# A three-model-block kernel on one core: the first attention stage in one-tile slots that also hold the first layer's memory keys and values

### Which function is being tuned?

```python
# first stage: differential attention
h = rms_norm(x, a_norm)
att = diff_attention(h, a_w_qkv, q_gain, k_gain, lam..., a_sub_gain, ...)   # rope, softmax(1) - lambda*softmax(2), rms
x = x + att @ a_w_o
x = x + squared_relu_mlp(x, ...)
...
# second block, layer l (of 2)
p = h @ w_in[l]                      # conv, retention q k v g, spatial gate z, 3 x 1024 gates
merged = g_a * conv(...) @ w_a_out + g_b * (silu(g) * retention(q, k, v)) @ w_b_out + g_c * spatial(...) @ w_c_out
x = x + merged @ w_o[l]
mm = rmsnorm(mem, norm_mem[l])       # depends on nothing but the input mem
k, v = mm @ xa_k[l], mm @ xa_v[l]
x = x + softmax(q @ k.T) @ v @ xa_o[l]
```

### What was edited?

The first stage becomes 24 slots of one weight tile each: twelve tiles of query, key and value weights, eight tiles of memory keys and values of layer 0, four of the output projection. After each slot's tile, `a_slot` does what is due of either unit's attention; unit 0 begins at slot 6 and unit 1 at slot 11. The memory's keys are computed already transposed. Keys and values are stored to DRAM and loaded back in layer 0, where their eight tiles are gone. In both layers the steps of retention stand one gate chunk earlier, and in layer 0 the transposes of the spatial gate and of retention stand in the last gate chunk.

```diff
+        def mem_tiles(l):
+            for nm in ("xa_k_2", "xa_v_2"):
+                for c in (0, 512): chunk_tiles(a[nm][l], c)
...
+        mem_tiles(0)
+        halves_tiles(a["a_w_o"][0])
...
+            if l:
+                mem_tiles(l)
...
+        A_FROM = (6, 11)
+        A_UNITS, A_MEM, A_OUT = 12, 20, 24
...
             # TensorE
+            def a_slot(n):
+                if n == A_UNITS - 1:
+                    turned_at["mem"] = c.tu
+                    turn(memr[:, :, 0:D // 2], 4, lambda g: [("mem scaled",)])
+                for i in range(NA):
+                    s = n - A_FROM[i]
+                    if s == 0:
+                        uq[i] = turned_at["q", i] = c.tu
+                        unit_turn(i, 0)
+                    if s == 1:
+                        uk[i] = turned_at["k", i] = c.tu
+                        unit_turn(i, 1)
+                    if 2 <= s <= 5:
+                        scores(i, s - 2)
+                    if 4 <= s <= 7:
+                        up[(i, s - 4)] = turned_at["p", i, s - 4] = c.tu
+                        turn_p(i, s - 4)
+                    if 5 <= s <= 8:
+                        av(i, s - 5)
+                if n in (A_FROM[0] + 11, A_MEM + 1):
+                    i = 0 if n < A_MEM else 1
+                    turned_at["o", i] = c.tu
+                    turn(nat[:, :, i * 512:i * 512 + 512], 4, lambda g: [("o", i, t) for t in range(T)])
...
-            for i in range(NA):
-                unit(i, i - 1 if i else None, hT[0], hT[0], tx[0])
-            drain_unit(NA - 1, 0, 1)
+            for n in range(A_UNITS):
...
+                tile(hT[0], 4 * (n % 2), ACCB, n % 2 == 0, n % 2 == 1, tx[0] if n < 6 else None, free)
+                c.ch += n % 2
+                a_slot(n)
+            for n in range(2):
+                up_chunk(turned_at["mem"] if n == 0 else None, mem_rest if n == 0 else None, a_slot, A_UNITS + 2 * n)
+            for n in range(A_UNITS + 4, A_MEM):
...
+                a_slot(n)
...
+            tile(hT[1], 0, ACCB, True, False, turned_at["o", 0], lambda t, half: ("acc free", ch - 1, t))
+            a_slot(A_MEM)
+            pe.wait_ge(*at("exp", NA - 1, 3))
+            tile(hT[1], 0, SCB, True, False)
+            a_slot(A_MEM + 1)
+            tile(hT[1], 4, ACCB, False, True, turned_at["o", 1] - 2)
+            c.ch += 1
+            tile(hT[1], 4, SCB, False, True, None, None, None, lambda: x_half(1, 0))
...
             # TensorE, the layers of the second block
+                for s in range(2):
+                    pe.wait_ge(*at("ret rope", l, T - 1))
...
                 for gi in range(6):
+                    if gi < 5:
+                        chunk(hT[0])
+                    elif l:
+                        chunk(hT[0], hooks=(None, lambda: mem_half(0)))
+                    else:
+                        chunk(hT[0], hooks=(sgn_turn, on_turn))
                     if gi == 0:
...
+                        ret_scores(0)
                     if gi == 1:
-                        ret_scores(0)
-                    if gi == 2:
                         ret_av(0)
                         ret_scores(1)
+                    if gi == 2:
+                        ret_av(1)
...
-                chunk(hT[0], tn[0], 0, 4, early=lambda: mem_half(1))
-                tile(hT[0], 4, ACCB, False, True, tn[1] - 2, None, on_turn, sgn_turn)
...
+                if l:
+                    chunk(hT[0], tn[0], 0, 4, early=lambda: mem_half(1))
...
+                if l == 0:
+                    pe.wait_ge(*at("mem back"))
                 xa_scores(0)
...
             # VectorE
-            for i in range(NA):
-                unit(i, i - 1 if i else None)
-            drain_unit(NA - 1, lambda k: gcol("sub", 0))
-            rest_to_x(1, lambda k: gcol("sub", 0))
+            for n in range(A_OUT):
+                for i in range(NA):
+                    if 0 <= n - A_FROM[i] - 4 < 4:
+                        combine_a(i, n - A_FROM[i] - 4)
...
+                tick()
+                for i in range(NA):
+                    if 0 <= n - A_FROM[i] - 2 < 4:
+                        maxes(i, n - A_FROM[i] - 2)
+                if n < A_UNITS and n % 6 in (1, 3):
+                    heads_rms(n // 6, n % 6 // 2)
...
+                    if n == A_FROM[i] + 9:
+                        norm_o(i)
...
             # GpSimd
+                    pool.dma_start(mem_keys, kms.rearrange("p k s -> p (k s)")).then_inc(*mark("mem_stored", None, 16))
...
+                    pool.dma_start(kmf, mem_keys).then_inc(*mark("mem_back", None, 16))
+                    pool.dma_start(vmf, mem_values).then_inc(*mark("mem_back", ("mem back",), 16))
```

More of the change, by code:

```diff
@@ L152, in build @@
         ACCB = [[ACC], [ACC + 1]]
+        SCB = [[SC], [SC + 1]]
         rows, grow = [], {}
@@ L185, in mlp_tiles, with halves_tiles @@
                     wide_tile(a["m_w_down"][l], 4 * (j - 1)); wide_tile(a["m_w_down"][l], 4 * (j - 1) + 2)
+        def mem_tiles(l):
+            for nm in ("xa_k_2", "xa_v_2"):
+                for c in (0, 512): chunk_tiles(a[nm][l], c)
+        def halves_tiles(w):
+            for k0 in (0, 4):
+                for n0 in (0, 512):
+                    tiles.append((4, 512, [(kxn(w, k0, 4, n0, 512), 0, 512)]))
         for u in units[:2]:
             for w, c in unit_weights(u): chunk_tiles(w, c)
-        for c in (0, 512): chunk_tiles(a["a_w_o"][0], c)
+        mem_tiles(0)
+        halves_tiles(a["a_w_o"][0])
         mlp_tiles(0)
@@ L309, in score_banks, with prob @@
         def score_banks(i, p):
-            return ACC if i in LAST and p % 2 else SC
+            return ACC if i == NU - 1 and p % 2 else SC
         def late_turns(i):
             return i is not None and units[i][0] == "a"
-        def probs(i, p):
-            return pr_odd if i in LAST and p % 2 else pr
+        def prob(i, p, h):
+            if units[i][0] == "a" and p % 2:
+                return prT[h][:, 1, :]
+            return (pr_odd if i in LAST and p % 2 else pr)[:, h, :]
+        A_FROM = (6, 11)
+        A_UNITS, A_MEM, A_OUT = 12, 20, 24
+        turned_at = {}
         @block.sync
@@ L437, in scores @@
                 bank = score_banks(i, p)
-                if i in LAST and p:
+                if i == NU - 1 and p:
                     for t in range(T):
@@ L465, in turn_p @@
                     pe.wait_ge(*at("a", i, p))
-                    transposes([probs(i, p)[:, 0, j * P:(j + 1) * P] for j in range(3)])
+                    transposes([prob(i, p, 0)[:, j * P:(j + 1) * P] for j in range(3)])
                 else:
@@ L469, in turn_p @@
                     for h in range(2):
-                        transposes([probs(i, p)[:, h, j * P:(j + 1) * P] for j in range(3)])
+                        transposes([prob(i, p, h)[:, j * P:(j + 1) * P] for j in range(3)])
             def av(i, p):
@@ L560, in drain_unit, with up_chunk @@
                 chunk(hT[1], late=lambda: x_half(v, 0))
-            def up_chunk(v, early=None):
+            def up_chunk(turned=None, early=None, slot=None, n=0):
                 ch = c.ch
@@ L588, in up_chunk @@
                     c.m += 1
-                c.ch += 1
+                    if k0 == 4:
+                        c.ch += 1
+                    if slot is not None:
+                        slot(n + k0 // 4)
             def mlp(v):
                 G = FF // 512
-                up_chunk(v, lambda: x_half(v, 1))
+                up_chunk(tx[v], lambda: x_half(v, 1))
                 for j in range(1, G + 1):
                     if j < G:
-                        up_chunk(v)
+                        up_chunk()
                     for i in range(2):
@@ L612, in _ @@
             x_half(0, 1)
-            for i in range(NA):
-                unit(i, i - 1 if i else None, hT[0], hT[0], tx[0])
-            drain_unit(NA - 1, 0, 1)
+            for n in range(A_UNITS):
+                ch = c.ch
+                free = (lambda t, half: ("acc free", ch - 1, t)) if ch and n % 2 == 0 else None
+                tile(hT[0], 4 * (n % 2), ACCB, n % 2 == 0, n % 2 == 1, tx[0] if n < 6 else None, free)
[4 more added lines that the diff above has]
+            for n in range(A_UNITS + 4, A_MEM):
+                ch = c.ch
+                free = (lambda t, half: ("acc free", ch - 1, t)) if n % 2 == 0 else None
+                tile(hT[0], 4 * (n % 2), ACCB, n % 2 == 0, n % 2 == 1, None, free)
+                c.ch += n % 2
+                a_slot(n)
+            ch = c.ch
+            tile(hT[1], 0, ACCB, True, False, turned_at["o", 0], lambda t, half: ("acc free", ch - 1, t))
[4 more added lines that the diff above has]
+            tile(hT[1], 4, ACCB, False, True, turned_at["o", 1] - 2)
+            c.ch += 1
+            tile(hT[1], 4, SCB, False, True, None, None, None, lambda: x_half(1, 0))
+            turned_at["A end"], turned_at["A chunks"] = c.tu, c.ch
             mlp(1)
@@ L704, in _ @@
```

(213 more changed lines are left out.)

59 lines of the change are left out of this document (36 added, 23 removed).

### Where does the old version spend its time?

One profiled execution on the slowest core, in us unless ns is written; L12 is line 12 of the kernel. 1 busy time (PEld: TensorE's weight loads), 2 busy tenths in 40 slices (PEclk: granted clock), 3 DMA queues, 4 the chain that ended last, 5 costly groups with the idle time before them and its releaser, 6 DMA issues.

```text
span 1867.2 us, 23188 instructions
## 1 busy us (share of the span) xinstructions
PE 1783.1 (95%) x9282; PEld 1497.2 (80%) x9282; DVE 1111.0 (60%) x1473; ACT 926.1 (50%) x1202; POOL 281.4 (15%) x209
## 2 busy tenths in 40 slices
PE   7778999979999999999999999999999999999997
PEld 5557999868887779998888887888888888888886
DVE  6676655666666656555476474655565667546554
ACT  5354444545655555444564545544455454554442
POOL 2620000066678610000200000000012000000000
PEclk9889999989999999999999999999999999999999
DMA  7223555443433425555754543555665544535561
GB/s 256 91 90 105 192 195 185 159 148 124 135 118 131 136 68 196 188 180 177 241 188 160 177 161 113 177 184 186 196 207 181 174 169 158 180 110 195 188 194 68
DMA packets 158746, 302.64 MB, mean 162 GB/s; under 512 B 5467, under 2 KB 52960, under 8 KB 158640
## 3 DMA queue, kind: packets, MB, share of 16 engines
q1 hardware_dynamic: 157520, 297.16, 47.9%
q0 software_dynamic: 1120, 4.00, 0.8%
HBM read 300.09 MB, written 1.05 MB: 161 GB/s over the span
## 4 chain that ended last, share of the span: by engine, by line
PE 81%; DVE 10%; ACT 4%; POOL 2%; issue 2%; DMA 0%; SPq 0%; DVEq 0%; ACTq 0%; POOLq 0%
PE ps L389 21%; PE ps L391 21%; PE ps L390 21%; PE ps L359 4%; PE ps L581 3%; PE ps L583 3%; PE ps L582 3%; DVE wlo L1217 3%; ACT whi L806 2%; ACT work L886 1%; DVE mx L1298 1%; PE ps L455 1%; PE ps L770 1%; POOL work L1800 1%; DVE st L1283 1%
## 5 line engine op out<-in xcount | busy, mean ns | idle before, releaser
L1217 DVE TENSOR_TENSOR wlo<-raw,whi 128x2048 fp32r<-128x2048 f32 x280 | 657.2, 2352 | 498.5 <-ACT whi L806 498.2
L389 PE MATMUL ps<-whi,hT_hi 128*128 128x512 f32 (+1 forms) x2000 | 794.3, 397 | 8.4 <-DVE wlo L1217 3.8
L391 PE MATMUL ps<-whi,hT_lo 128*128 128x512 f32 (+1 forms) x2000 | 779.4, 390 | 0.0
L390 PE MATMUL ps<-wlo,hT_hi 128*128 128x512 f32 (+1 forms) x2000 | 778.4, 389 | 0.0
L806 ACT ACTIVATE whi<-raw 128x2048 fp32r<-128x2048 f32 x280 | 535.7, 1914 | 387.8 <-PE ps L391 332.0
L389 PEld LDWEIGHTS ps<-whi,hT_hi 128*128 128x128 f32 x2000 | 378.3, 189 | 90.4 <-issue 11.1
L391 PEld LDWEIGHTS ps<-whi,hT_lo 128*128 128x128 f32 x2000 | 377.2, 189 | 79.3
L390 PEld LDWEIGHTS ps<-wlo,hT_hi 128*128 128x128 f32 x2000 | 378.5, 189 | 72.6
L581 PE MATMUL ps<-hT_hi,whi 128*128 128x256 f32 x512 | 145.1, 283 | 0.2
L583 PE MATMUL ps<-hT_hi,wlo 128*128 128x256 f32 x512 | 144.9, 283 | 0.0
L582 PE MATMUL ps<-hT_lo,whi 128*128 128x256 f32 x512 | 144.9, 283 | 0.0
(11 more groups left out here) (162 smaller groups left out, 1224.6 us busy)
## 6 DMA issues: line engine op xcount, KB each, us to landing
raw<-in_w_in SPq DMA_DIRECT2D x46, 1024.0 KB, 5.1
raw<-in_w SPq DMA_DIRECT2D x88, 512.0 KB, 4.5
raw<-in_m_w_up SPq DMA_DIRECT2D x32, 1024.0 KB, 5.2
raw<-in_m_w_down SPq DMA_DIRECT2D x32, 1024.0 KB, 4.9
raw<-in_kv_w SPq DMA_DIRECT2D x24, 1024.0 KB, 5.2
raw<-in_w SPq DMA_DIRECT2D x22, 1024.0 KB, 4.9
raw<-in_a_w_qkv SPq DMA_DIRECT2D x12, 1024.0 KB, 5.8
raw<-in_b_w_q SPq DMA_DIRECT2D x12, 1024.0 KB, 5.1
```

What stands on the lines that cost most here:

```text
L389: pe.matmul(acc, xh, wh, start=start and k == 0, stop=False)
L390: pe.matmul(acc, xh, wl, start=False, stop=False)
L391: ins = pe.matmul(acc, xl, wh, start=False, stop=stop and k == kc - 1)
L1217: vec.tensor_tensor(wlo[:, m % SPLIT, :], raw[:, m % RAW, :], whi[:, m % SPLIT, :], ALU.subtract).then_inc(*mark("lo_ready", ("lo", m)))
```

### How long did it take before?

| what | value |
|---|---|
| median of 3 runs (lowest to highest) | 1870.19 us (1869.36 to 1870.36) |
| span of the profiled execution | 1867.2 us |
| TensorE matmuls busy | 1783.1 us (95%) |
| VectorE busy | 1111.0 us (60%) |
| ScalarE busy | 926.1 us (50%) |
| GpSimd busy | 281.4 us (15%) |
| share of TensorE in the chain that ended last | 81% |

### Faster or slower?

The kernel now needs 0.98% less time.

The changed kernel takes 1851.19 us (1850.4 to 1852.27 in four runs) against 1870.18 us before: 19.0 us or 1.0% less, a ratio of 0.9902 with a 95% interval of 0.989 to 0.9913. The profiled execution spans 1848.1 us.

The account below looks back on a forecast made before the run. TensorE was taken to set the end almost everywhere except in the first stage, where it waits on attention. Stage growth 14 us plus retention 1 us minus layer saving 48 us gave -33 us: 1837 us, 8 times in 10 between 1826 and 1853.

Parts of the forecast that it names:

- The layer's saving: Layer 0: eight tiles and their transposes occupy 51.6 us; about 3 us of transposes stay, so it loses about 48 us.
- The stage's growth: First stage: 44 us of added work less 30 us of recovered idle time and clock, so 14 us longer.
- I take 22 of the 27.5 us back, and about 8 us of low clock: First stage: finer slots hide 22 of 27.5 us of TensorE waits and regain about 8 us of low clock.
- the 44 us of the prediction: Work added to the first stage: the layer's 48 us less about 4 us for sixteen vanished key transposes.
- The named risk: First stage: VectorE's and ScalarE's in-order queues cost 60 us of waits, no clock regained, about 1899 us; chance of slower 0.06.

### Why was the prediction right in its direction and 14 us too hopeful?

The measured gain of 19.0 us (1870.2 to 1851.2 us) has one main cause: eight weight tiles of work that depends on nothing but an input, the first layer's memory keys and values, moved from a stretch that TensorE fills into one where it waited for the attention's steps. With the new slots and the earlier retention but without that move the kernel took 1868.6 us beside 1869.2 us, which the kernel before took when timed beside it. The tiles cost 47.9 us in the layer and 28.8 us in the first stage. The forecast was 1837 us, and the measured time lies near the upper end of its range of 1826 to 1853 us.

**The layer's saving was right.** The prediction took 48 us out of layer 0 (the first layer of the second block) for eight tiles and their transposes, and charged 1 us for the retention chain, which loses the cover of two tiles but starts two tiles earlier. From the first request of the second block to that of the cross-attention's queries, layer 0 went from 237.9 to 190.6 us, 47.3 us less. No wait for keys and values coming back from memory appears, and layer 1, with the same retention order, neither gained nor lost.

**The stage's growth was mis-sized.** The step that failed is "I take 22 of the 27.5 us back, and about 8 us of low clock", hence a stage 14 us longer. The 27.5 us are what TensorE's tile products and its transposes of queries, keys and softmax lost to waits in the first stage before; in those two groups 22.1 us remain (11.8 + 10.3), so only 5.4 us came back. The stage's end moved from 175.0 to 203.7 us, 28.7 us. Over the whole stage TensorE's idle time fell from 32.4 to 21.5 us: 10.9 us came back, not 22, and half of it in groups that the prediction had not counted. Matmul busy time grew from 127.6 to 167.2 us, 39.6 us; if the added work is the 44 us of the prediction, about 4 us came from the clock (mean 0.87 before, 0.95 after), not 8. The stage thus grew 14.7 us more than forecast (11.1 us of idle time and 3.6 us of clock), and this is the 14 us, within 1 us, by which the forecast of 1837 us fell short of 1851.2. The clock could have given more: in a run that left out four of the five GpSimd operations of each of this stage's rotations, the same matmuls were busy for 161.9 us at clock 1.00, 5.3 us less than 167.2.

**What kept the two longest holes open was VectorE, late in two places because its short operations wait for GpSimd's.** The new stage puts the memory's norm and the first combinations of the softmaxes into VectorE's in-order queue while GpSimd rotates queries and keys. Operations of 0.16 us took up to 1.26 us there, the block of the memory's norm 11.1 us, and the first combination 5.6 us, behind an inverse root of 4.2 us. TensorE waited 6.7 us for a weight remainder behind the norm and 6.1 us for the combination, and the granted clock fell to 0.85 and 0.77 in the stretches around these waits. With four of five rotation operations left out the norm took 5.4 us, the combination 3.1 us and the inverse root ahead of it 2.4 us, idle time was 9.2 us, the clock 1.00, and the kernel took 1834.1 us. As that kernel also has its rotations done earlier, the 16 to 17 us that it takes less than the change as made are an upper bound for what the waits on GpSimd cost. With the rotation whole and only the norm moved two slots later, behind two more tile remainders, the 6.7 us wait was gone and the kernel took 1844.5 us: 6 to 7 us of the shortfall was the block's place in the queue. The wait for the combination stayed (6.9 us).

**The named risk was the right place at the wrong scale.** The prediction's way to a slower kernel was in-order queues that make each of the 24 slots wait 2.5 us. VectorE's queue did cause the waits, but two long ones, not one in each slot: from 125 to 155 us TensorE was busy without a hole, at full clock, with attention steps in every slot. The profile of the kernel before could have told of it: GpSimd was busy for 14.14 of the 15 us from 50 to 65 us, and short VectorE operations put there meet it.

### What carries over to other kernels?

Work that depends on inputs alone can go wherever TensorE waits; it then costs its length less the holes it fills and the clock it saves, here 28.8 us in place of 47.9. Finer interleaving without such work gave nothing that could be measured (1868.6 beside 1869.2 us). Before steps are placed in VectorE's in-order queue, see what GpSimd runs at that time and which tile's remainder stands behind them: a chain of twelve tiny operations and two scalings cost 11.1 us ahead of an urgent tile, and moving that block by two slots gave 6 to 7 us back.

### What did the runs show of the hardware?

Short VectorE operations on data in SBUF were held until the GpSimd instruction beside them ended. Four of five in succession ended 0.02 to 0.03 us after it, with 0.66 us beside GpSimd's 0.74 and 1.14 beside 1.30, and the operations that started in the gap between two GpSimd instructions took 0.16 us. The cost of such a chain of tiny operations beside GpSimd thus follows the length of GpSimd's instructions more than their own. Not every operation is held: a reduction of 1024 columns took 1.21 us beside GpSimd and 1.22 us where GpSimd ran nothing. It goes the other way too: the first GpSimd operation on 512 columns, which began while a tile's remainder ran on VectorE (2.29 us, its usual time), took 3.18 us in place of about 1.3. With the memory's norm moved two slots later, two GpSimd operations on 256 columns took 2.79 and 2.78 us beside two remainders, in place of 0.74.

The Trainium skill, SBUF — State Buffer, section Who interferes with whom, says that VectorE and GpSimd share one pair of ports under an exclusive lock, which a VectorE instruction takes when it has two inputs in SBUF or runs in a two-port mode: who issues first has it for the whole instruction, and the other is blocked. By that rule these durations are waits for a lock. The trace agrees in both directions, with the numbers above.
